# Scaling the rows by 1/rms: from VectorE to ScalarE, in an encoder layer on eight cores

## The chip, the cores and the metric

One Trainium2 chip, eight cores. Each core runs the same program on one of the eight sequences of the batch; the cores exchange nothing. The metric is the device time of the slowest core in microseconds (us). TensorE (PE in the profile), VectorE (DVE), ScalarE (ACT), GpSimd (POOL) and SyncE (SP, which here only issues DMAs) each run their own list of instructions in order; they wait for one another by semaphores.

## The reference

One encoder layer on `x` of 8 x 4096 x 1024 float32. The front of the kernel computes the part up to the attention:

```
n = rms_norm(x, attn_norm_g)              # y = x * rsqrt(mean(x*x) + eps) * g
q, k, v, xr, gr = split(n @ w_in)         # 1024 -> 5 x 512
xc = centred_depthwise_conv(xr)           # width 4 over positions, 512 channels
for both directions:
    r, i = sigmoid(block_diag(xc, w_r)), sigmoid(block_diag(xc, w_i))
    a = exp(-8 * r * softplus(-lam));  u = sqrt(1 - a*a) * (i * xc)
    h = scan(a, u)                        # forward: h[t] = a[t]*h[t-1] + u[t]
y_lru = gelu(gr) * (h_fwd + h_bwd)
```

Behind it come the differential attention with a relative bias, the output projection with a residual, a SwiGLU feed-forward with its own norm, and a final norm. The change touches only the first line, `n`.

## The kernel before

The kernel has a front and a main part. The main part (attention, output projection, feed-forward; a plan of steps written out ahead) starts when the front has ended and is not touched.

The front works through 4096 rows in eight blocks of 512 (`b` = 0 to 7), each of four row tiles of 128 (tile `m` = 4b + s). Every engine has one list written out by hand; the loops of ScalarE, VectorE and SP run two blocks longer than the projections, since the gates of a block come one block later and its scan two blocks later.

The way of a row tile: SP loads it into one of four buffers `xt`. ScalarE sums its squares (`square`, L451). POOL makes 1/rms from the sum (`rstd`, two small operations, L678). VectorE multiplies the 128x1024 tile by it, one factor per row, and writes bfloat16 into one of two buffers `nb` (`scale`, L581). PE transposes it in eight 128x128 pieces (`turn`, L393), VectorE copies the result into `nT` (`take_turned`, L589). When all four tiles of a block are in `nT`, PE can project it. The norm's gain `g` is multiplied into the weights once, by VectorE, in block 0 (`scale_weights`).

PE's list for block b is twenty projections (`project`, L401, idx 0 to 19, eight matmuls each): X (idx 0 to 3), G (4 to 7), K (8 to 11), Q (12 to 15), V (16 to 19), into four rotating PSUM banks. Projection n waits until projection n - 4 has been evicted: VectorE evicts X and K, ScalarE evicts G (with gelu), Q and V. Behind idx 10, 11, 12, 13, 14, 16, 17, 18 PE puts the gate matmuls 0 to 7 of the block before (`gates`, L423; two matmuls each, one bank per matmul), and behind idx 11, 13, 15, 17 the transposes of the four row tiles of the block after.

ScalarE's list: the square roots of block b - 2 (`roots`), the four G evictions, four squares of the next block's tiles, and then, for idx 10 to 19, the Q and V evictions and the gates of block b - 1 (L516 to L520). A gate is a tanh `tr` (L487), a tanh `ti` (L492) and an exponential (L500). `ti` has two buffers: that of gate p waits until VectorE has used that of gate p - 2 (`gated_input`, L604). PE's matmuls of gate p wait for the two tanhs of gate p - 1, which free the two banks.

VectorE's list: four X evictions, one large product for the scan (L553), then for each of four channel groups a scan, a convolution (four operations) and, from the second on, one K eviction; then the last K eviction and the eight gated inputs with the four copies of transposed rows among them. The four scales of a block stand behind the second and the third K eviction (tiles 0 and 1) and behind the first and the second copy of transposed rows (tiles 2 and 3; L646, L658). In front of the loop, tiles 0 to 3 of block 0 are squared by ScalarE, and VectorE alternates scales and copies.

The semaphore `s_nb` counts scales. PE's transposes wait for it, and so do SP's loads of x, four tiles later (L259).

Of the kernel before, what the change touches and what calls it, by code (L numbers as in the profile page):

```python
# [10 lines left out]
ALU = mybir.AluOpType  # L11
AF = mybir.ActivationFunctionType
# [5 lines left out]
NT = T // P  # L18
TB = 512
NB = T // TB  # L20
# [208 lines left out]
COL0 = {"X": 1536, "G": 2048, "K": 512, "Q": 0, "V": 1024}  # L229
GATES_AFTER = {10: 0, 11: 1, 12: 2, 13: 3, 14: 4, 16: 5, 17: 6, 18: 7}  # L230
TURN_AFTER = {11: 0, 13: 1, 15: 2, 17: 3}
XR = 4


# [22 lines left out]
def load_x_first(k, sp, m):  # L257
    if m >= XR:
        sp.wait_ge(k.s_nb, m - XR + 1)  # L259
        sp.wait_ge(k.s_sq, m - XR + 1)  # L260
    sp.dma_start(out=k.xt[m % XR][:], in_=k.x_d[m * P:(m + 1) * P, :]).then_inc(k.d_xt[m % XR], 16)

# [24 lines left out]
def dve_bias(k, dve):  # L287
    for n in range(3):
        dve.wait_ge(k.s_gvm, n + 1)
        dve.tensor_copy(out=k.gv_sb[:, n * 512:n * 512 + gv_cols(n)], in_=k.pg[n % 2][0:NH, 0:gv_cols(n)]).then_inc(k.s_gv, 1)  # L290


def act_bias(k, act):
    act.wait_ge(k.d_gv, 16)
    act.activation(out=k.gv_sb[:], in_=k.gv_sb[:], func=AF.Exp).then_inc(k.s_gvx, 1)
# [96 lines left out]
def pe_front(k, pe):  # L392
    def turn(m):  # L393
        pe.wait_ge(k.s_nb, m + 1)
        if m >= 2:
            pe.wait_ge(k.s_nT, m - 1)
        for j in range(DC):
            t = pe.transpose(out=k.ptr[m % 2][:, j, :], in_=k.nb[m % 2][:, j * P:(j + 1) * P], identity=k.ident[:])  # L398
        t.then_inc(k.s_tr, 1)
# [23 lines left out]
    def gates(b, p):  # L423
        c, d = divmod(p, 2)
        q = 8 * b + p
        if d == 0:
            pe.wait_ge(k.s_xcb, NH * b + c + 1)
        if q:
            pe.wait_ge(k.s_tr_g, 2 * q - 1)
        pe.matmul(k.pg[0][:], lhsT=k.wbd[:, d * 8 + c, :], rhs=k.XCb[:, c, :], start=True, stop=True).then_inc(k.s_gmm, 1)  # L430
        if q:
            pe.wait_ge(k.s_tr_g, 2 * q)
        pe.matmul(k.pg[1][:], lhsT=k.wbd[:, d * 8 + 4 + c, :], rhs=k.XCb[:, c, :], start=True, stop=True).then_inc(k.s_gmm, 1)
# [6 lines left out]
    for b in range(NB + 1):  # L440
        for idx in range(GROUPS):
            if b < NB:
                project(b, idx)
            if b >= 1 and idx in GATES_AFTER:
                gates(b - 1, GATES_AFTER[idx])
            if b + 1 < NB and idx in TURN_AFTER:
                turn(4 * (b + 1) + TURN_AFTER[idx])


def act_front(k, act):  # L450
    def square(m):  # L451
        act.wait_ge(k.d_xt[m % XR], 16 * (m // XR + 1))
        if m:
            act.wait_ge(k.s_sq, m)
        act.activation(out=k.junk[:], in_=k.xt[m % XR][:], func=AF.Square, accum_out=k.stat[:, m:m + 1]).then_inc(k.s_sq, 1)

    def evict(b, idx):
        n = GROUPS * b + idx
        kind, c = KIND[idx // NH], idx % NH
        act.wait_ge(k.s_fil, n + 1)  # L460
        if kind == "G":
            if c == 0 and b >= 2:
                act.wait_ge(k.d_gst, 16 * (b - 1))
            act.activation(out=k.Gb[b % 2][:, c, :], in_=k.pj[n % 4][:], func=AF.Gelu_apprx_tanh).then_inc(k.s_eva, 1)
        elif kind == "Q":
            if c == 0 and b >= 2:
                act.wait_ge(k.d_qst, 16 * (b - 1))
            act.activation(out=k.qst[b % 2][:, c, :], in_=k.pj[n % 4][:], func=AF.Copy, scale=0.125).then_inc(k.s_eva, 1)
        else:
            if c == 0 and b >= 2:  # L470
                act.wait_ge(k.d_vst, 16 * (b - 1))
            act.copy(out=k.vst[b % 2][:, :, c, 0:P], in_=k.pj[n % 4][:].rearrange("p (h d) -> p h d", h=NH)).then_inc(k.s_eva, 1)

    def roots(b):
        for half in range(2):
            act.wait_ge(k.s_a2, 8 * (b + 1))
            rows = slice(half * NH, (half + 1) * NH)
            act.activation(out=k.W[:, rows, :], in_=k.W[:, rows, :], func=AF.Sqrt, scale=-0.25, bias=0.25).then_inc(k.s_root, 1)

    def gates(b, p):  # L480
        c, d = divmod(p, 2)
        q = 8 * b + p
        col = d * 4 + c
        act.wait_ge(k.s_gmm, 2 * q + 1)
        if q >= 2:
            act.wait_ge(k.s_exp, q - 1)
        act.activation(out=k.tr_[q % 2][:], in_=k.pg[0][:], func=AF.Tanh, scale=0.5,  # L487
                       bias=k.cst[:, CC_HB + col:CC_HB + col + 1]).then_inc(k.s_tr_g, 1)
        act.wait_ge(k.s_gmm, 2 * q + 2)
        if q >= 2:  # L490
            act.wait_ge(k.s_ix, q - 1)
        act.activation(out=k.ti_[q % 2][:], in_=k.pg[1][:], func=AF.Tanh, scale=0.5,  # L492
                       bias=k.cst[:, CC_HB + 8 + col:CC_HB + 8 + col + 1]).then_inc(k.s_tr_g, 1)
        act.wait_ge(k.s_tr_g, 2 * q + 1)
        if b:
            if d == 0:
                act.wait_ge(k.s_scan, NH * (b - 1) + c + 1)
            elif c == 0:
                act.wait_ge(k.d_ast, 16 * b)
        act.activation(out=k.A[:, d * NH + c, :], in_=k.tr_[q % 2][:], func=AF.Exp, scale=k.cst[:, CC_CSH + col:CC_CSH + col + 1],  # L500
                       bias=k.cst[:, CC_CSH + col:CC_CSH + col + 1]).then_inc(k.s_exp, 1)

    for m in range(4):
        square(m)
    for b in range(NB + 2):
        if b >= 2:
            roots(b - 2)
        for s in range(4):
            if b < NB:
                evict(b, 4 + s)  # L510
        for s in range(4):
            if b + 1 < NB:
                square(4 * (b + 1) + s)
        if b == 1:
            act_bias(k, act)
        for idx in range(10, GROUPS):  # L516
            if b < NB and idx >= 12:
                evict(b, idx)
            if 1 <= b <= NB and idx in GATES_AFTER:
                gates(b - 1, GATES_AFTER[idx])  # L520


def dve_front(k, dve):
# [54 lines left out]
                conv.link(t)  # L578
        t.then_inc(k.s_xc, 1)

    def scale(m):  # L581
        dve.wait_ge(k.d_xt[m % XR], 16 * (m // XR + 1))
        dve.wait_ge(k.s_rstd, m + 1)
        if m >= 2:
            dve.wait_ge(k.s_tr, m - 1)
        dve.tensor_scalar(out=k.nb[m % 2][:], in0=k.xt[m % XR][:], scalar1=k.stat[:, NT + m:NT + m + 1],  # L586
                          scalar2=None, op0=ALU.mult).then_inc(k.s_nb, 1)

    def take_turned(m):  # L589
        b, s = divmod(m, 4)  # L590
        dve.wait_ge(k.s_tr, m + 1)
        if b >= 2 and s == 0:
            dve.wait_ge(k.s_fil, GROUPS * (b - 1))
        dve.tensor_copy(out=k.nT[b % 2][:, :, s * P:(s + 1) * P], in_=k.ptr[m % 2][:]).then_inc(k.s_nT, 1)

    def scale_weights(kind):

        dve.wait_ge(k.d_win[kind], 32)
        for j in range(DC):
            w = k.win[:, j, COL0[kind]:COL0[kind] + TB]  # L600
            dve.tensor_scalar(out=w, in0=w, scalar1=k.prm[:, PC_G1 + j:PC_G1 + j + 1], scalar2=None,  # L601
                              op0=ALU.mult).then_inc(k.s_win, 1)
# [10 lines left out]

    dve.memset(k.H[:, :, 0:1], 0.0).then_inc(k.s_carry, 1)
    for m in range(4):
        scale(m)
        if m:
            take_turned(m - 1)
    take_turned(3)
    dve_bias(k, dve)  # L620
    scale_weights("X")
    edge_count = 0
    for b in range(NB + 2):
        if b < NB:
            for c in range(4):
                evict(b, c)
        if b == 0:
            scale_weights("G")
            scale_weights("K")
        if b <= NB:  # L630
            edges(b)
            edge_count += 1 if b in (0, NB) else 2
        if b >= 2:
            inputs_of_scan(b - 2)
        if b == 1:
            dve.wait_ge(k.s_edge, edge_count)
        for c in range(4):
            if b >= 2:
                scan(b - 2, c)
            if 1 <= b <= NB:  # L640
                if c == 0:
                    dve.wait_ge(k.s_edge, edge_count)
                convolve(b - 1, c)
            if c >= 1 and b < NB:
                evict(b, 8 + c - 1)
                if b + 1 < NB and c >= 2:  # L646
                    scale(4 * (b + 1) + c - 2)
        if b < NB:
            evict(b, 11)
        if b == 0:  # L650
            scale_weights("Q")
            scale_weights("V")
        for p in range(8):
            if 1 <= b <= NB:
                gated_input(b - 1, p)
            if b + 1 < NB and p % 2 == 1:
                take_turned(4 * (b + 1) + p // 2)
                if p < 5:  # L658
                    scale(4 * (b + 1) + 2 + p // 2)


def cast_pieces(k, pool, first, last):
# [772 lines left out]
```

## Time and profile before

| | |
|---|---|
| median of 3 runs | 2643.71 us (2643.0 to 2647.42) |
| profiled execution | 2641.77 us, span of its slowest core (core 3) 2640.7 us |
| spans of the eight cores | 2629.5 to 2640.7 us |
| busy share: PE, DVE, ACT, POOL | 89%, 50%, 56%, 11% |
| chain that ended last | PE 76%, DVE 9%, issue 7%, ACT 4% |

The span is the time from a core's first to its last instruction. A busy share is an average over the whole span. The front takes the first 500 us or so, a fifth; there PE does not work without gaps, and what a change in the front is worth is read from the front's own timeline.

### The profile page before, as it was taken

How to read it: one execution, taken by the hardware profiler on the slowest of the kernel's cores; microseconds unless marked ns; L12 is line 12 of the kernel's file. 1: busy time of each engine (PE TensorE's matmuls, PEld its weight loads, DVE VectorE, ACT ScalarE, POOL GpSimd, SP SyncE). 2: the span in 40 equal slices, each digit the busy share in tenths (PEclk: the TensorE clock that was granted, in tenths of full speed). 3: DMA queues.
4: the chain of work that ended last, by engine and by line, in shares of the span. 5: the costliest groups of instructions: out<-in, count | busy, mean ns of one | idle time of the engine just before them, and what ended most of it. 6: DMA issues, size and time to landing. Idle time of an engine off the chain costs nothing.

```text
span 2640.7 us, 48941 instructions; the slowest of 8 cores (2629.5 to 2640.7 us)
## 1 busy us (share of the span) xinstructions
PE 2362.7 (89%) x17030; PEld 1230.3 (47%) x17030; DVE 1307.7 (50%) x1803; ACT 1477.6 (56%) x1597; POOL 278.0 (11%) x416
## 2 busy tenths in 40 slices
PE   3988786468899989998999999999999999999898
PEld 1433332235455545554555555545554555555443
DVE  2567775433544354445444544554445443544443
ACT  1566565769556556655665566556655665566210
POOL 1333432200000010001000000100000000000100
PEclk9999898689899999999999999999998999999999
DMA  8367986755545344433553355245533552453152
GB/s 157 96 193 170 183 193 146 198 153 149 167 122 151 96 145 143 149 107 112 156 149 106 108 152 160 95 115 147 146 107 86 157 151 92 124 140 108 65 144 64
DMA packets 319900, 356.53 MB, mean 135 GB/s; under 512 B 15400, under 2 KB 241832, under 8 KB 318672
## 3 DMA queue, kind: packets, MB, share of 16 engines
q1 hardware_dynamic: 312512, 328.22, 43.2%
q0 software_dynamic: 7152, 25.17, 6.6%
q8 instruction: 147, 2.41, 0.4%
q14 instruction: 89, 0.73, 0.1%
HBM read 319.67 MB, written 78.23 MB: 151 GB/s over the span
## 4 chain that ended last, share of the span: by engine, by line
PE 76%; DVE 9%; issue 7%; ACT 4%; POOL 1%; SPq 1%; DMA 1%; DVEq 0%; ACTq 0%; POOLq 0%
PE ps_x L1015 25%; PE ps_o L967 16%; PE ps_x L1021 12%; PE ps_s L954 11%; PE ps_pj L420 6%; PE ps_x L1006 4%; ACT sb_PT L1054 2%; DVE sb_XC L575 2%; DVE sb_H L562 1%; DVE sb_PT L1138 1%; DVE sb_XC L571 1%; PE ps_x L1010 1%; ACT sb_P L1049 1%; DVE sb_kst L538 0%; PE ps_x L954 0%
## 5 line engine op out<-in xcount | busy, mean ns | idle before, releaser
L1054 ACT ACTIVATE sb_PT<-ps_s,sb_farb 128x1024 bf16<-128x1024 f32 x788 | 881.4, 1119 | 608.1 <-PE ps_s L954 607.7
L1015 PE MATMUL ps_x<-sb_n2T,sb_wr 128*128 128x512 bf16 x2816 | 706.8, 385 | 17.7 <-DVE sb_ga L1099 12.0
L967 PEld LDWEIGHTS ps_o<-sb_vr,sb_PT 128*128 128x128 bf16 x8192 | 548.0, 100 | 258.8 <-issue 66.4
L967 PE MATMUL ps_o<-sb_vr,sb_PT 128*128 128x129 bf16 x8192 | 652.6, 224 | 14.7 <-DVE sb_PT L1138 10.7
L954 PE MATMUL ps_s<-sb_qb,sb_kr 64*128 64x512 bf16 x1920 | 383.0, 394 | 73.6 <-ACT sb_PT L1054 40.9
L1015 PEld LDWEIGHTS ps_x<-sb_n2T,sb_wr 128*128 128x128 bf16 x2816 | 236.5, 98 | 352.5 <-issue 145.3
L1099 DVE SCALAR_TENSOR_TENSOR sb_ga<-sb_tg,ps_x 128x512 f32<-128x512 f32 x176 | 120.7, 686 | 465.3 <-ACT sb_tg L1062 465.2
L1021 PE MATMUL ps_x<-sb_wd,sb_actT 128*128 128x512 bf16 x1408 | 348.1, 381 | 0.0
L1138 DVE TENSOR_TENSOR sb_PT<-sb_P,sb_strip 128x1024 bf16<-128x1024 f32 x184 | 224.2, 1224 | 210.1 <-ACT sb_P L1049 109.3
L1049 ACT ACTIVATE sb_P<-ps_s 128x1024 f32<-128x1024 f32 x172 | 176.7, 1028 | 160.3 <-PE ps_s L954 152.7
L420 PE MATMUL ps_pj<-sb_nT,sb_win 128*128 128x512 bf16 x1024 | 241.1, 393 | 20.1 <-DVE sb_win L601 8.6
L1021 PEld LDWEIGHTS ps_x<-sb_wd,sb_actT 128*128 128x128 bf16 x1408 | 118.7, 97 | 163.4 <-issue 54.2
L954 PEld LDWEIGHTS ps_s<-sb_qb,sb_kr 64*128 64x128 bf16 x1920 | 95.9, 93 | 184.6 <-issue 98.1
L420 PEld LDWEIGHTS ps_pj<-sb_nT,sb_win 128*128 128x128 bf16 x1024 | 102.2, 101 | 148.6 <-issue 40.2
L1062 ACT ACTIVATE sb_tg<-ps_x 128x512 f32<-128x512 f32 x176 | 104.1, 592 | 112.6 <-PE ps_x L1015 112.6
L1105 DVE SCALAR_TENSOR_TENSOR sb_hblk<-ps_x,sb_hblk 128x512 f32<-128x512 f32 x64 | 44.1, 690 | 229.1 <-PE ps_x L1021 229.1
L1103 DVE TENSOR_TENSOR sb_actT<-sb_ga,ps_x 128x512 bf16<-128x512 f32 x176 | 120.4, 684 | 17.8 <-PE ps_x L1015 8.3
L1236 POOL TENSOR_SCALAR sb_rs<-sb_var 128x4 f32<-128x4 f32 x32 | 12.2, 383 | 1087.6 <-DVE sb_var L1166 1087.6
L1243 POOL TENSOR_SCALAR sb_rr<-sb_ss 128x1 f32<-128x1 f32 x64 | 17.3, 271 | 814.0 <-DVE sb_junkm L1110 814.0
L1089 DVE TENSOR_TENSOR sb_hblk<-sb_hblk,ps_x 128x512 f32<-128x512 f32 x64 | 43.9, 686 | 88.8 <-PE ps_x L1006 88.8
L398 PE MATMUL ps_ptr<-sb_ident,sb_nb 128*128 128x128 bf16 x256 | 23.1, 244 | 72.0 <-DVE sb_nb L586 72.0
L701 POOL TENSOR_TENSOR sb_W<-sb_A 128x512 f32<-128x512 f32 x64 | 74.5, 1165 | 78.2 <-ACT sb_A L500 76.8
(100 smaller groups left out, 1830.6 us busy)
## 6 DMA issues: line engine op xcount, KB each, us to landing
sb_wr<-w_gate_b SPq DMA_DIRECT2D x88, 512.0 KB, 4.7
sb_wr<-w_up_b SPq DMA_DIRECT2D x88, 512.0 KB, 6.0
sb_vr<-v_s SPq DMA_DIRECT2D x128, 260.0 KB, 4.0
sb_kr<-k_s SPq DMA_DIRECT2D x128, 256.0 KB, 3.2
sb_strip<-gvx_scr SPq DMA_DIRECT2D x32, 576.5 KB, 5.9
sb_xt<-x SPq DMA_DIRECT2D x32, 512.0 KB, 8.2
sb_hblk<-x SPq DMA_DIRECT2D x32, 512.0 KB, 5.1
sb_wr<-w_out_b SPq DMA_DIRECT2D x32, 512.0 KB, 4.8
```

The source lines that it names most:

```text
L420: m = pe.matmul(k.pj[n % 4][:], lhsT=lhs, rhs=rhs, start=(j == 0), stop=(j == DC - 1))
L954: m = pe.matmul(out[:, w, :], lhsT=kc[rows, cols], rhs=k.qb[u % 2][rows, :], start=True, stop=True)
L967: m = pe.matmul(out_region(k, r), lhsT=k.PT[g % NPT][:, w, s * P:(s + 1) * P], rhs=vc[:, kt % KT_CHUNK, 0:129], start=(kt == 0 and r % 3 = ...
L1006: m = pe.matmul(bank(k, g), lhsT=lhs, rhs=slot[:].rearrange("p (e n) -> p e n", e=4)[:, e % 4, :], start=(e == 0), stop=(e == DC - 1))
L1015: m = pe.matmul(bank(k, g), lhsT=slot[:].rearrange("p (j n) -> p j n", j=DC)[:, j, cols], rhs=k.n2T[:, j, :], start=(j == 0), stop=(j == D ...
L1021: m = pe.matmul(bank(k, g), lhsT=k.actT[:, f, g.a * P:(g.a + 1) * P], rhs=k.wd[:, f, g.b * TB:(g.b + 1) * TB], start=(f == 0), stop=(f == ...
L1049: act.activation(out=k.P32[n % 2][:], in_=src, func=AF.Exp).then_inc(k.s_p, 1)
L1054: act.activation(out=k.PT[g % NPT][:], in_=src, func=AF.Exp, bias=k.farb[:, h, side:side + 1]).then_inc(k.s_p, 1)
L1062: act.activation(out=k.tg[m % 2][:], in_=bank(k, g), func=AF.Tanh, scale=0.5).then_inc(k.s_tanh, 1)
L1099: dve.scalar_tensor_tensor(out=k.ga[:], in0=k.tg[m % 2][:], scalar=1.0, in1=bank(k, g), op0=ALU.add, op1=ALU.mult).then_inc(k.s_free, 1)
L1103: dve.tensor_tensor(out=k.actT[:, g.a, :], in0=k.ga[:], in1=bank(k, g), op=ALU.mult).then_inc(k.s_free, 1)
L1138: dve.tensor_tensor(out=k.PT[g % NPT][:], in0=k.P32[NEAR_BEFORE[g] % 2][:], in1=k.strip[u % 2][:, J:J - TB:-1].unsqueeze(1).to_broadcast([ ...
```

## The change

The function `scale` moves from VectorE's list into ScalarE's. VectorE's `tensor_scalar` becomes an `activation` with the function Copy and the per-row factor as its scale operand. It waits for 1/rms and for the transposes that free the buffer; the wait for the loaded tile goes. In the loop, the scales of tiles 0 and 1 of the next block stand ahead of gates 0 and 1, those of tiles 2 and 3 behind the evictions of idx 14 and 16 and ahead of gates 4 and 5. In front of the loop, scale m - 1 stands behind square m, and the last scale behind that. VectorE's copies of transposed rows stay where they were. PE's, POOL's and SP's lists are not edited.

```diff
+SCALE_BEFORE = {10: 0, 11: 1, 14: 2, 16: 3}
...
+    def scale(m):
+        act.wait_ge(k.s_rstd, m + 1)
+        if m >= 2:
+            act.wait_ge(k.s_tr, m - 1)
+        act.activation(out=k.nb[m % 2][:], in_=k.xt[m % XR][:], func=AF.Copy,
+                       scale=k.stat[:, NT + m:NT + m + 1]).then_inc(k.s_nb, 1)
+
     for m in range(4):
         square(m)
+        if m:
+            scale(m - 1)
+    scale(3)
...
         for idx in range(10, GROUPS):
             if b < NB and idx >= 12:
                 evict(b, idx)
+            if b + 1 < NB and idx in SCALE_BEFORE:
+                scale(4 * (b + 1) + SCALE_BEFORE[idx])
             if 1 <= b <= NB and idx in GATES_AFTER:
                 gates(b - 1, GATES_AFTER[idx])
...
-    def scale(m):
-        dve.wait_ge(k.d_xt[m % XR], 16 * (m // XR + 1))
-        dve.wait_ge(k.s_rstd, m + 1)
-        if m >= 2:
-            dve.wait_ge(k.s_tr, m - 1)
-        dve.tensor_scalar(out=k.nb[m % 2][:], in0=k.xt[m % XR][:], scalar1=k.stat[:, NT + m:NT + m + 1],
-                          scalar2=None, op0=ALU.mult).then_inc(k.s_nb, 1)
...
     for m in range(4):
-        scale(m)
-        if m:
-            take_turned(m - 1)
-    take_turned(3)
+        take_turned(m)
...
                 evict(b, 8 + c - 1)
-                if b + 1 < NB and c >= 2:
-                    scale(4 * (b + 1) + c - 2)
...
                 take_turned(4 * (b + 1) + p // 2)
-                if p < 5:
-                    scale(4 * (b + 1) + 2 + p // 2)
```

## Rows read from the trace of the kernel before

**Rows 1.** Spans of two cores and their mean granted TensorE clock.
```profile
core 3: 2640.7 us, clock 0.953
core 5: 2638.9 us, clock 0.957
```

**Rows 2.** Timeline, core 3, PE: start us, duration us, line, tiles, [idle before <-releaser].
```profile
137.40 19.15 PE L420 MATMUL ps_pj<-sb_nT,sb_win 128*128 128x512 bf16 x88 [1.41 <-DVE sb_nT L594]
...
165.75 1.01 PE L398 MATMUL ps_ptr<-sb_ident,sb_nb 128*128 128x128 bf16 x8 [6.61 <-DVE sb_nb L586]
...
174.14 0.38 PE L433 MATMUL ps_pg<-sb_XCb,sb_wbd 128*128 128x512 bf16 x1 [1.99 <-ACT sb_ti L492]
...
400.67 19.15 PE L420 MATMUL ps_pj<-sb_nT,sb_win 128*128 128x512 bf16 x88 [1.41 <-DVE sb_nT L594]
...
435.74 0.58 PE L433 MATMUL ps_pg<-sb_XCb,sb_wbd 128*128 128x512 bf16 x1 [4.79 <-ACT sb_ti L492]
```

**Rows 3.** Timeline, core 5, PE: the starts of blocks 2 and 7.
```profile
136.64 19.15 PE L420 MATMUL ps_pj<-sb_nT,sb_win 128*128 128x512 bf16 x88 [1.40 <-DVE sb_nT L594]
...
396.58 19.15 PE L420 MATMUL ps_pj<-sb_nT,sb_win 128*128 128x512 bf16 x88 [1.40 <-DVE sb_nT L594]
```

**Rows 4.** Timeline, core 3, ScalarE in block 2.
```profile
169.93 0.60 ACT L468 ACTIVATE sb_qst<-ps_pj 128x512 bf16<-128x512 f32 x1 [7.75 <-PE ps_pj L420]
...
173.31 0.69 ACT L492 ACTIVATE sb_ti<-ps_pg,sb_cst 128x512 bf16<-128x512 f32 x1 [2.20 <-DVE sb_IX L611]
...
174.60 0.58 ACT L468 ACTIVATE sb_qst<-ps_pj 128x512 bf16<-128x512 f32 x1
...
176.93 0.60 ACT L468 ACTIVATE sb_qst<-ps_pj 128x512 bf16<-128x512 f32 x1
177.41 0.70 ACT L487 ACTIVATE sb_tr<-ps_pg,sb_cst 128x512 bf16<-128x512 f32 x1
...
179.26 0.63 ACT L468 ACTIVATE sb_qst<-ps_pj 128x512 bf16<-128x512 f32 x1
...
186.96 0.69 ACT L492 ACTIVATE sb_ti<-ps_pg,sb_cst 128x512 bf16<-128x512 f32 x1
```

**Rows 5.** Timeline, core 3, VectorE in block 2: the first two scales.
```profile
164.50 1.00 DVE L586 TENSOR_SCALAR sb_nb<-sb_xt,sb_stat 128x1024 bf16<-128x1024 f32 x1
...
171.00 0.77 DVE L586 TENSOR_SCALAR sb_nb<-sb_xt,sb_stat 128x1024 bf16<-128x1024 f32 x1
```

**Rows 6.** Groups by line: count | busy us, mean ns | idle before, releaser.
```profile
L1054 ACT ACTIVATE sb_PT<-ps_s,sb_farb 128x1024 bf16<-128x1024 f32 x788 | 881.4, 1119 | 608.1 <-PE ps_s L954 607.7
```

**Rows 7.** Timeline, core 3, all engines ahead of block 0.
```profile
32.08 1.06 ACT L455 ACTIVATE sb_junk<-sb_xt 128x1024 bf16<-128x1024 f32 x1
...
33.33 1.06 ACT L455 ACTIVATE sb_junk<-sb_xt 128x1024 bf16<-128x1024 f32 x1
...
37.02 0.75 DVE L586 TENSOR_SCALAR sb_nb<-sb_xt,sb_stat 128x1024 bf16<-128x1024 f32 x1 [6.11 <-POOL sb_stat L683]
...
40.97 0.75 DVE L586 TENSOR_SCALAR sb_nb<-sb_xt,sb_stat 128x1024 bf16<-128x1024 f32 x1
...
50.11 8.57 PE L420 MATMUL ps_pj<-sb_nT,sb_win 128*128 128x512 bf16 x32 [2.77 <-DVE sb_win L601]
```

**Rows 8.** Stretches, core 3: length, busy us per engine (instructions), granted clock, DMA share, GB/s.
```profile
226.80:229.70 2.90, 2.90 (x11) 1.05 (x9) 2.90 (x4) 2.22 (x4) 1.61 (x2) 0.58 1.10 221
435.70:438.70 3.00, 2.96 (x8) 1.11 (x9) 1.27 (x2) 2.95 (x5) 1.04 (x1) 0.50 0.20 66
```

**Rows 9.** Timeline, core 3, block 0: an eviction and a transpose.
```profile
84.83 0.60 ACT L468 ACTIVATE sb_qst<-ps_pj 128x512 bf16<-128x512 f32 x1 [1.28 <-PE ps_pj L420]
...
86.30 0.61 PE L398 MATMUL ps_ptr<-sb_ident,sb_nb 128*128 128x128 bf16 x8
```

**Rows 10.** Timeline, core 3, ScalarE in block 1: first and last tanh of its gates.
```profile
116.03 0.66 ACT L487 ACTIVATE sb_tr<-ps_pg,sb_cst 128x512 bf16<-128x512 f32 x1
...
134.99 0.69 ACT L492 ACTIVATE sb_ti<-ps_pg,sb_cst 128x512 bf16<-128x512 f32 x1
```

## The prediction

> **What bounds the kernel now.** I read the span of each core first, then the shares of the chain that ended last, then the front (the first half millisecond) engine by engine in order of time; nothing after it is touched, except that it starts when the front ends. Core 3 sets the time with 2640.7 us, core 5 has 2638.9 [rows 1]; the profiled execution is 2641.77, so 1.07 us lie around the span, and it is 1.94 us under the median of 2643.71.
>
> In the front a block of 512 rows has a period. On core 3 the five blocks b = 2 to 6 take from 137.40 to 400.67 us, 263.27 us [rows 2]; on core 5 they take 396.58 - 136.64 = 259.94 us, 51.99 each [rows 3]. Most cores look like core 5. The 3.33 us by which core 3 is longer lie in two of its blocks.
>
> The reader should see three waits of PE in a block. At the first transpose PE stands 6.61 us until VectorE's first scaled row tile; at the second matmul of gate 3 (at 174.14) it stands 1.99 us for ScalarE's second tanh of gate 2 [rows 2]; at the start of the next block it stands 1.41 us for the last copy of transposed rows [rows 2]. That tanh itself waits 2.20 us for VectorE's first gated input [rows 4], as both tanh buffers are in use. VectorE reaches it only after four scans, four convolutions, the K evictions and two of the scales. So the first half of a block is VectorE's, and the 6.61 us at the transpose are a stall in front of another stall: PE could not pass gate 3 sooner anyhow. From there on PE and ScalarE share the path: ScalarE's second tanh of gate 7 (186.96) releases the last gated input, then the last copy, then PE's next block, and that short way does not change.
>
> **What the change removes: VectorE.** Two scales lie ahead of the first gated input: 1.00 and 0.77 us long [rows 5], less about 0.08 each by which neighbours overlap: 1.6 us. Bounds: twice the shorter (1.4) and twice the longer (2.0). The tanh of gate 2 so starts at 171.7 instead of 173.31. The other two scales of a block lie where VectorE waits for ScalarE: nothing. VectorE's removed wait on the loaded rows is implied by the wait on 1/rms. The step issues no DMA. Its semaphore also releases loads of x on SP: the last load of a block will wait for the fourth scale and so go out later than now; behind it on SP stands only the V store, which waits for the block's last eviction, later still, and those rows are squared only after eight projections of the next block (8 x 1.73 us): nothing.
>
> **What it adds: ScalarE.** A scale is an ACTIVATE of 128x1024 float32 with one per-row operand. The nearest row is the exponential with a per-row bias, 1119 ns [rows 6]; the square of the same input without such an operand takes 1.06 us [rows 7]. I take 1.12 long and 1.03 until the next one starts; bounds 0.96 and 1.12.
>
> *Scales 0 and 1 of a block* come ahead of gates 0 and 1. ScalarE later stands idle for 7.75 us before its first Q eviction [rows 4]; 2.06 us of work and a wait of under 1 us for POOL's 1/rms lie inside that. Behind the waiting scale stand the gates 0 and 1, and PE behind them waits as much longer there, but still ahead of the tanh of gate 2. Nothing; without the cover, up to 3 us a block.
>
> *Scales 2 and 3* come after the gated-input wait, where ScalarE is close to full. Its work from the second tanh of gate 2 to the second tanh of gate 7, from [rows 4]: 1.29 (that tanh and its exponential, 173.31 to 174.60), four times an eviction with a gate at 2.33 (176.93 to 179.26), two bare evictions at 0.48 (176.93 to 177.41), a tanh at 0.57: 12.1 us, in 13.65 us (186.96 - 173.31), so 1.5 us are idle. With two scales it is 14.2 us plus what idle time is left.
>
> The clock sets that. PE now comes to gate 3 with a shorter stall ahead of it and then waits there: VectorE hands over K eviction 1 at 164.5 (where the removed scale began [rows 5]), projection 13 takes 1.73 (19.15 us for 88 matmuls [rows 2], 8 of them), so PE stands from 166.6 to 172.5, 5.9 us. In the last block, which has no scales, a stall of 4.79 us at the same matmul [rows 2] is followed by a granted clock of 0.50, that is 1.2 GHz, for 435.7 to 438.7 us [rows 8]. Today the low clock meets the transpose and projection 12 and is hidden behind gate 3's wait; then it meets projection 14, which ScalarE must evict. I take 3.3 us at half clock, 1.6 us lost: from 172.5 gate 3, the transpose (now after it, with its data ready) and projection 14 end at 176.5, evicted from 176.75. ScalarE would be free at 171.7 + 1.29 + 2.33 = 175.3: idle 1.4. Then eviction 14, scale 2, gate 4, eviction 15 (0.48 + 1.03 + 1.85 + 0.48) to 180.6; projection 16 ends at 176.5 + 0.43 + 1.73 + 0.45 + 1.73 = 180.8, evicted from 181.1: idle 0.5. The second tanh of gate 7 starts at 171.7 + 14.2 + 1.9 = 187.8 instead of 186.96. **A block of 51.99 becomes 52.9, five of them +4.5 us**; against core 3's own 263.27 only +1.2.
>
> By the Trainium skill (TensorE: Matmul & The Clock Gate, part 1, on the clock gate), a PE left idle falls to the lower clock and gets the higher one back only after sustained work, by a watch that runs free of the kernel. Stalls of 6.61 and 4.79 us ahead of a low clock agree with the first half. By the second half, where the low stretch lies shifts from block to block, which is the second rival.
>
> *Before the loop.* Today ScalarE does four squares 1.25 apart [rows 7], and VectorE scales as POOL delivers, the first at 37.02, the fourth done at 40.97 + 0.75 = 41.72. In the new order scale 0 stands between squares 1 and 2 and waits for POOL, which is late (VectorE waited 6.11 us for it [rows 7]) because it first issues weight loads. So: scale 0 at 37.02, square 2 at 38.05, scale 1 at 39.3, square 3 at 40.3, scale 2 at 41.55, scale 3 at 42.6, done 43.75 to 43.95: **+2.1 us** (bounds 1.5 and 2.5). What follows is a chain without slack: last transpose, bias matmuls, VectorE's copies and its scaling of the X weights, for which PE waits 2.77 us [rows 7].
>
> *Block 0.* Scale 2 follows the eviction that starts at 84.83: 84.83 + 0.48 + 1.12 = 86.43, where the transpose ran at 86.30 [rows 9]; scale 3 likewise. **+0.4 us** (0 to 0.6).
>
> *Block 1* has no scans, so VectorE holds nobody up and frees nothing. ScalarE goes from gate 0 at 116.03 to the second tanh of gate 7 at 134.99 [rows 10], 18.96 us. Its work there is seven gates at 1.85, seven evictions at 0.48, a tanh: 17.0. Four scales make it 21.1, and a little waiting for PE stays: 21.3. **+2.3 us** (bounds 1.5, three scales in the idle time, and 4.1, all four added). Blocks 7 and later have no scale.
>
> **Sum.** 2.1 + 0.4 + 2.3 = 4.8 us, and 4.5 for the five blocks: 9.3 us on a core like core 5, whose 2638.9 becomes 2648.2; core 3 gets 4.8 + 1.2 = 6.0 and 2646.7. Core 5 would then be the slowest: 2648.2 + 1.07 = 2649.3 profiled, and with 1.94 to the median **2651 us**, 0.28% slower. Its own range is 2647 to 2656. Two tenths of a percent (5.3 us) is about what a measurement here can tell from no change.
>
> **Rivals.**
> - *Clock stays up after gate 3* (0.18). The stall is in pieces now. Then the 1.9 us of idle time go, a block is 51.0, five give back 5.0 us against 4.8 us added: core 5 keeps 2639, about 2642. Against it: the stall of 4.79 us was enough in the last block.
> - *A second low stretch in every block* (0.14). Core 3 has one at 226.8 to 229.7 us (granted 0.58) [rows 8], in the second half of block 3, and pays 3.33 / 2 = 1.67 us for it; the new order has many short PE waits. Five times 1.67 more: about 2660. The trace shows it in only two of five blocks of core 3 and none on core 5.
> - *ScalarE has room, and VectorE's gain counts* (0.06), the faster side. The place is gates 3 to 7, the price two scales against 1.5 us of idle time; it decides for this if a scale takes under 0.75 us. Then a block loses 1.6 to 2.0: five times -1.8 plus 4.8 is -4.2 on core 5, 2634.7, and the run ends near 2638. Against it: no ACTIVATE of this size took under 1 us.
> - *The copy with a per-row factor brings its own table load* (0.02): some 1.3 us ahead of each scale and again ahead of the next tanh, well over 2670. The copying evictions between tanh and exponential have none today.
>
> **How the numbers follow.** Forecast 0.60. Of it about 0.43 lies above 2649.0 and 0.17 below. Slower by over 0.2%: 0.43 + 0.14 + 0.02 = 0.59; within: 0.17 + 0.18 = 0.35; faster: 0.06. The range runs from the first rival to the second, 2641 to 2660; left out are the faster side, the table loads and the edges of both rivals, just under 0.2.
>
> **What would show it.** In the changed trace: scale 1.12 us on ScalarE; the tanh of gate 2 some 34.3 us into the block rather than 35.9; PE's wait for scaled rows gone and one of 5 to 6 us at gate 3 in its place, with 0.50 granted after it; ScalarE without a gap from eviction 14 to gate 7 except about 0.5 us; blocks of 52.9; the first projection at 52.2 rather than 50.11. A block under 51.5, or a low clock that is not on projection 14, makes the forecast wrong; so does a scale under 0.9 us.

## The result, and the profile after

The changed kernel takes 2660.09 us (median of five runs, lowest 2659.45), the kernel before 2644.68 over its five: a ratio of 1.0057, with an interval from 1.0044 to 1.0070. It is 15.4 us slower, where 7.3 (2651 against 2643.71) was forecast. One of the five runs of the changed kernel took 2885.88 us in a slower state of the chip, with a lower granted clock on one die, and is left out of the ratio. The profiled execution took 2664.95 us and its slowest core is again core 3; beside it stands core 5, as in [rows 1]:

```profile
core 3: 2663.9 us, clock 0.959
...
core 5: 2646.7 us, clock 0.964
```

PE of core 3 answers to [rows 2] (timeline: start, duration, line, tiles, idle before and its releaser):

```profile
52.28 9.83 PE L421 MATMUL ps_pj<-sb_nT,sb_win 128*128 128x512 bf16 x32 [2.77 <-DVE sb_win L606]
...
146.11 19.15 PE L421 MATMUL ps_pj<-sb_nT,sb_win 128*128 128x512 bf16 x88 [1.87 <-DVE sb_nT L599]
...
169.17 0.61 PE L399 MATMUL ps_ptr<-sb_ident,sb_nb 128*128 128x128 bf16 x8
...
181.63 0.59 PE L434 MATMUL ps_pg<-sb_XCb,sb_wbd 128*128 128x512 bf16 x1 [6.05 <-ACT sb_ti L493]
182.01 1.06 PE L399 MATMUL ps_ptr<-sb_ident,sb_nb 128*128 128x128 bf16 x8
182.86 3.62 PE L421 MATMUL ps_pj<-sb_nT,sb_win 128*128 128x512 bf16 x8
...
187.13 2.14 PE L421 MATMUL ps_pj<-sb_nT,sb_win 128*128 128x512 bf16 x8
...
200.79 19.15 PE L421 MATMUL ps_pj<-sb_nT,sb_win 128*128 128x512 bf16 x88 [1.54 <-DVE sb_nT L599]
...
419.33 19.15 PE L421 MATMUL ps_pj<-sb_nT,sb_win 128*128 128x512 bf16 x88 [1.54 <-DVE sb_nT L599]
```

Read it from the top. The transpose at 169.17 waits for nothing: the stall of 6.61 us for scaled rows is gone. The stall now stands at the second matmul of gate 3, 6.05 us, as forecast, and what follows it is slow: eight transposes in 1.06 us instead of 0.61, projection 14 (182.86) in 3.62 us where eight matmuls at full clock take 1.89. The block lasts 200.79 - 146.11 = 54.68 us, and the five from 146.11 to 419.33 take 273.22, where [rows 2] give 263.27.

The stretches behind the stall, core 3 (length, busy us of PE, PEld, DVE, ACT, POOL with instructions, granted clock, DMA share, GB/s), answer to [rows 8]:

```profile
181.60:184.30 2.70, 2.67 (x13) 1.67 (x14) 1.21 (x3) 2.70 (x5) 1.04 (x1) 0.50 1.03 269
184.30:187.00 2.70, 2.70 (x8) 0.91 (x6) 1.00 (x2) 0.65 (x2) 1.04 (x1) 0.50 0.74 187
187.20:200.70 13.50, 11.50 (x63) 5.25 (x61) 3.97 (x6) 12.02 (x19) 3.90 (x4) 0.98 0.45 117
```

The granted clock is 0.50, that is 1.2 GHz, for both halves of 181.6 to 187.0, and soon after it is up for the rest of the block: it is still 0.50 for 187.40 to 187.60 and 0.95 for 187.60 to 187.80. That is one low stretch in which PE works for 6.0 us (181.63 to 187.6), not the 3.3 that the prediction took. In the second half of it ScalarE is busy for 0.65 of 2.70 us. Its own timeline, core 3, block 2, answers to [rows 4]:

```profile
166.50 1.15 ACT L508 ACTIVATE sb_nb<-sb_xt,sb_stat 128x1024 bf16<-128x1024 f32 x1 [0.96 <-POOL sb_stat L681]
...
180.80 0.69 ACT L493 ACTIVATE sb_ti<-ps_pg,sb_cst 128x512 bf16<-128x512 f32 x1 [5.92 <-DVE sb_IX L616]
...
186.58 0.60 ACT L469 ACTIVATE sb_qst<-ps_pj 128x512 bf16<-128x512 f32 x1 [2.05 <-PE ps_pj L421]
187.08 1.14 ACT L508 ACTIVATE sb_nb<-sb_xt,sb_stat 128x1024 bf16<-128x1024 f32 x1
188.12 0.68 ACT L488 ACTIVATE sb_tr<-ps_pg,sb_cst 128x512 bf16<-128x512 f32 x1
...
191.59 0.59 ACT L473 CAST sb_vst<-ps_pj 128x512 bf16<-128x512 f32 x1 [1.03 <-PE ps_pj L421]
...
198.34 0.73 ACT L493 ACTIVATE sb_ti<-ps_pg,sb_cst 128x512 bf16<-128x512 f32 x1
```

A scale takes 1.13 to 1.15 us, and the next instruction starts 1.04 us after it (187.08 to 188.12); the tanh behind it has no table load. The tanh of gate 2 starts 180.80 - 146.11 = 34.69 us into the block (before: 173.31 - 137.40 = 35.91). From it to the tanh of gate 7 are 17.54 us (before 13.65), and in them ScalarE waits twice for PE's projections: 2.05 us ahead of eviction 14 and 1.03 ahead of eviction 16.

Over all eight cores, between the projections that open the blocks (means, us):

| | first projection | block 0 | block 1 | blocks 2 to 6 | block 7 starts |
|---|---|---|---|---|---|
| before | 49.12 | 45.45 | 43.62 | 260.95 | 399.14 |
| after | 51.67 | 47.26 | 46.19 | 272.05 | 417.17 |
| difference | +2.55 | +1.81 | +2.57 | +11.10 | +18.03 |

The mean span of the cores rises by 16.2 us (2634.9 to 2651.1), so the time up to the start of block 7 (+18.03) has more than all of it, and about 1.9 us come back behind that.

### The profile page after: what moved, and what is told of

It reads as the page before. It is cut to its first block, busy times and chain, and to the rows that moved or that the text cites. A ratio compares the mean times of both kernels' runs of the same rounds, so it can differ in the third digit from the quotient of the medians.

```text
span 2663.9 us, 48909 instructions; the slowest of 8 cores (2643.6 to 2663.9 us)
## 1 busy us (share of the span) xinstructions
PE 2364.4 (89%) x17030; PEld 1227.0 (46%) x17030; DVE 1279.4 (48%) x1771; ACT 1508.8 (57%) x1629; POOL 272.6 (10%) x416
## 3 DMA queue, kind: packets, MB, share of 16 engines
q8 instruction: 147, 2.41, 0.4%
## 4 chain that ended last, share of the span: by engine, by line
PE 75%; DVE 8%; issue 7%; ACT 5%; DMA 2%; SPq 1%; POOL 1%; DVEq 0%; ACTq 0%; POOLq 0%
PE ps_x L1013 24%; PE ps_o L965 15%; PE ps_x L1019 12%; PE ps_s L952 11%; PE ps_pj L421 6%; PE ps_x L1004 4%; ACT sb_PT L1052 2%; DVE sb_XC L588 2%; DVE sb_H L575 1%; DVE sb_PT L1136 1%; DMA sb_vr<-v_s 1%; DVE sb_XC L584 1%; ACT sb_P L1047 1%; ACT sb_ti L493 1%; PE ps_x L1008 0%
## 5 line engine op out<-in xcount | busy, mean ns | idle before, releaser
L616 DVE SCALAR_TENSOR_TENSOR sb_IX<-sb_ti,sb_XC 128x512 bf16<-128x512 bf16 x64 | 48.1, 761 | 92.6 <-ACT sb_ti L493 92.6
```

## Experiments

After the result two theories stood. **A**: a block is longer because the low clock is exposed: gate 3's wait is now PE's only long one, so the slow stretch falls on projections that ScalarE must evict. **B**: a block is longer because ScalarE's loaded half got 2.1 us of scales, whatever the clock. Where scales are divided between ScalarE and VectorE, each scale also waits for the one before it. The diffs are cut to the lines that matter (`...` marks a gap); e1 to e4 stand against the changed kernel, e5 and e6 against e4, e7 against e6. "Blocks" are blocks 2 to 6 of all eight cores, 40 in each trace.

**e1: only scales 0 and 1 of a block on ScalarE, in its idle part.** The first four scales, ahead of the loop, are VectorE's again.

```diff
-SCALE_BEFORE = {10: 0, 11: 1, 14: 2, 16: 3}
+SCALE_BEFORE = {10: 0, 11: 1}
 # VectorE, behind take_turned in the gated inputs
+                if p < 5:
+                    scale(4 * (b + 1) + 2 + p // 2)
```

> Only the first two scales of a block (tiles 0 and 1) go to ScalarE, where they fill idle time; tiles 2 and 3 and the four ahead of the loop stay on VectorE. Theory A, the low clock moved onto the path: VectorE reaches its first gated input earlier, PE waits some 6 us at gate 3 instead of 6.6 us at the transpose, the granted clock falls to 0.50 there, and projection 14 and what follows run slow where ScalarE waits for them. Then blocks 2 to 6 are about 53.6 us, longer than the 51.97 of before, although ScalarE's loaded half got nothing. Theory B, ScalarE's added work in the second half of a block is the cause: without scales 2 and 3 there, a block is 51.97 less the 1.2 us that VectorE's chain gained, 50.8 us. First projection at 50.1 to 50.4 us in both.

PE of core 3, blocks 3 and 4:

```profile
233.06 0.59 PE L434 MATMUL ps_pg<-sb_XCb,sb_wbd 128*128 128x512 bf16 x1 [6.00 <-ACT sb_ti L493]
...
234.29 3.62 PE L421 MATMUL ps_pj<-sb_nT,sb_win 128*128 128x512 bf16 x8
...
286.71 0.59 PE L434 MATMUL ps_pg<-sb_XCb,sb_wbd 128*128 128x512 bf16 x1 [5.99 <-ACT sb_ti L493]
...
287.94 3.01 PE L421 MATMUL ps_pj<-sb_nT,sb_win 128*128 128x512 bf16 x8
```

Blocks take 52.0 to 53.7 us and core 3's alternate, 53.66 with a projection 14 of 3.62 us and 52.44 with one of 3.01; the five of a core take 264.56 us in the mean (before 260.95). So a block gets longer though ScalarE's loaded half got nothing and VectorE was relieved of two scales ahead of gate 2. From the tanh of gate 2 to that of gate 7 it takes 14.9 to 16.5 us with the work of before, where 35 of the 40 blocks of before take 13.6 to 13.7. That is A's sign; the size is under A's 53.6, since the low stretch is shorter in about every other block. The whole kernel took 2651.01 us in one run, beside 2642.82 for the kernel before.

**e2: only scales 2 and 3 on ScalarE, in its loaded part.**

```diff
-SCALE_BEFORE = {10: 0, 11: 1, 14: 2, 16: 3}
+SCALE_BEFORE = {14: 2, 16: 3}
 # VectorE, behind the K evictions
+                if b + 1 < NB and c >= 2:
+                    scale(4 * (b + 1) + c - 2)
```

> Only scales 2 and 3 of a block go to ScalarE, into its loaded half; 0 and 1 and the four ahead of the loop stay on VectorE. Theory A: PE's long wait stays at the first transpose, the low clock stays hidden behind the wait at gate 3, and two scales of 1.04 us meet 1.5 us of idle time: blocks 2 to 6 of 52.5 to 53.0 us. Theory B: the added work explains all that was lost, 54.65 less 51.97 plus the 1.2 us that VectorE's chain does not gain here: blocks of 55 to 56 us.

PE of core 0, block 2:

```profile
168.40 1.01 PE L399 MATMUL ps_ptr<-sb_ident,sb_nb 128*128 128x128 bf16 x8 [6.60 <-DVE sb_nb L600]
...
176.79 0.38 PE L434 MATMUL ps_pg<-sb_XCb,sb_wbd 128*128 128x512 bf16 x1 [1.45 <-ACT sb_ti L493]
...
177.47 1.89 PE L421 MATMUL ps_pj<-sb_nT,sb_win 128*128 128x512 bf16 x8
```

The stall is back at the transpose, the low clock falls on that and on projection 12, which gate 3's wait hides, and projection 14 runs at full clock. Still 36 of the 40 blocks take 53.1 to 53.5 us: the loaded half has its own price, 1.1 to 1.5 us for two scales, just above A's 52.5 to 53.0 and far from B's 55. The other four take 54.7 to 55.1, and they are the four in which projection 14 is slow (3.16 to 3.23 us instead of 1.89). So what the change costs has more than one cause. The whole kernel took 2652.67 us.

**e3: only the four scales ahead of the loop on ScalarE.**

```diff
-SCALE_BEFORE = {10: 0, 11: 1, 14: 2, 16: 3}
+SCALE_BEFORE = {}
```

> Only the four scales ahead of the loop go to ScalarE. Both theories: first projection 1.9 us later against the first square (52.0 to 52.3 on the slowest core). Blocks 2 to 6 as before, 51.97 or 53.66. Open is block 0, which was 3.65 us longer in the changed kernel: if the later start alone moves where the low clock ends, the X projections again take about 9.8 us (8.57 before) and the G and K projections 15.4 (13.97); if the loop's scales did it, they take 8.6 and 14.0.

The first projection starts at 50.99 in the mean (before 49.12), +1.9 us, on no core as late as the 52.0 to 52.3 expected (50.56 to 51.17); blocks 1 to 6 are those of before (43.72 for block 1 and 261.13 for the five, in the means). The whole kernel took 2645.97 us. The first projections of block 0 on cores 1 and 2 (two views):

```profile
51.16 9.78 PE L421 MATMUL ps_pj<-sb_nT,sb_win 128*128 128x512 bf16 x32 [2.76 <-DVE sb_win L618]
```
```profile
51.13 8.54 PE L421 MATMUL ps_pj<-sb_nT,sb_win 128*128 128x512 bf16 x32 [2.77 <-DVE sb_win L618]
```

The same 32 matmuls, started at the same time, take 9.78 or 8.54 us. They do so in the kernel before as well (8.40 to 9.51 by core). So how much of block 0 runs at the low clock differs from core to core in one kernel; the mean of block 0 here is 45.87, against 45.45.

**e4: the change, with PE kept busy in gate 3's wait.** The eight transposes of row tile 1 move ahead of gate 3's second matmul and are done twelve times over; each repeat writes the same data to the same place.

```diff
+        if p == 3 and b + 2 < NB:
+            turn(4 * (b + 2) + 1, WARM)       # WARM = 12
         if q:
             pe.wait_ge(k.s_tr_g, 2 * q)
...
-            if b + 1 < NB and idx in TURN_AFTER:
+            if b + 1 < NB and idx in TURN_AFTER and (b == 0 or idx != 13):
```

> The changed kernel, with the transposes of tile 1 moved ahead of the second matmul of gate 3 and done twelve times over (the same data into the same bank), so that PE works through its wait of 6 us there. Theory A: the granted clock stays at 1.00 there, projection 14 takes 1.9 us instead of 3.6, ScalarE's waits of 2.05 and 1.03 us ahead of evictions 14 and 16 all but go, and blocks 2 to 6 are 51.3 to 52.2 us instead of 54.65. Theory B: the waits come from the banks and ScalarE's own load, the clock is beside the point, and blocks stay above 54 us.

PE of core 1, its slowest, block 3, and the stretch behind the wait:

```profile
203.83 19.15 PE L423 MATMUL ps_pj<-sb_nT,sb_win 128*128 128x512 bf16 x88 [1.53 <-DVE sb_nT L603]
...
233.15 5.52 PE L401 MATMUL ps_ptr<-sb_ident,sb_nb 128*128 128x128 bf16 x96
239.37 0.38 PE L438 MATMUL ps_pg<-sb_XCb,sb_wbd 128*128 128x512 bf16 x1 [0.69 <-ACT sb_ti L497]
239.58 1.89 PE L423 MATMUL ps_pj<-sb_nT,sb_win 128*128 128x512 bf16 x8
...
255.72 19.15 PE L423 MATMUL ps_pj<-sb_nT,sb_win 128*128 128x512 bf16 x88 [1.54 <-DVE sb_nT L603]
```
```profile
239.40:242.00 2.60, 2.58 (x12) 1.17 (x13) 1.10 (x3) 2.60 (x5) 1.04 (x1) 1.00 0.74 226
```

The granted clock is 1.00 where the changed kernel has 0.50, projection 14 takes 1.89 us, and all 40 blocks of the eight cores take 51.87 to 52.02 us. ScalarE carries all four scales in them. So with PE at work in the wait, and tile 1's transposes out of the way behind it, a block with all four scales is what it was (51.97), and 54.6 - 51.9 = 2.7 us of a settled block, 2.5 in the mean over cores, go with the wait left empty. The whole kernel gained little here (2657.29 us in one run): block 1 has no such wait to fill, so the repeats stand in its way and it takes 50.8 us on most cores instead of 46.2.

**e5: the same place, but the transposes done once.** It tells the clock from the position.

```diff
-WARM = 12
+WARM = 1
```

> Control for the run before (e4_warm): the transposes of tile 1 stand ahead of the second matmul of gate 3 as there, but are done once, so PE still stands idle for some 5.5 us. Theory A (the low clock behind PE's idle time): the clock falls again, projection 14 again takes over 3 us, and blocks 2 to 6 keep most of their 54.65 us; only the transposes' own 0.85 us at the low clock leave that place: 53.8 to 54.7 us. Theory C, that the place of the transposes and not the clock made the gain of e4_warm: 51.9 to 52.5 us.

PE of core 0, blocks 2 and 3:

```profile
174.75 0.61 PE L401 MATMUL ps_ptr<-sb_ident,sb_nb 128*128 128x128 bf16 x8
180.97 0.59 PE L438 MATMUL ps_pg<-sb_XCb,sb_wbd 128*128 128x512 bf16 x1 [5.62 <-ACT sb_ti L497]
181.36 3.62 PE L423 MATMUL ps_pj<-sb_nT,sb_win 128*128 128x512 bf16 x8
...
235.61 3.17 PE L423 MATMUL ps_pj<-sb_nT,sb_win 128*128 128x512 bf16 x8
```

The clock still falls, and blocks take 52.2 to 54.3 us, 266.95 for five. Of the 12.5 us by which five blocks differ between the change (272.05) and e4 (259.54), the place alone gives 5.1 and the repeats 7.4. The place was worth more than A gave it: eight transposes at half clock no longer stand between gate 3 and projection 14, and 16 of the 40 low stretches are shorter (projection 14 in 3.0 to 3.2 us). So "the clock costs 2.5" holds for the wait left empty with work behind it, not for the clock by itself: that part is 1.5 a block.

**e6: e4 without its known losses.** The scales ahead of the loop are VectorE's, the repeats start with block 2, the first that has the wait; four scales on ScalarE in every block.

```diff
-        if p == 3 and b + 2 < NB:
+        if p == 3 and 1 <= b and b + 2 < NB:
...
-            if b + 1 < NB and idx in TURN_AFTER and (b == 0 or idx != 13):
+            if b + 1 < NB and idx in TURN_AFTER and (b < 2 or idx != 13):
```

> All four scales of a block on ScalarE, the four ahead of the loop back on VectorE, the twelvefold transposes only from block 2 on. Theory A: first projection as before, block 0 some 0.4 to 1.0 us and block 1 some 2.5 us longer, blocks 2 to 6 of 51.9 us as before: 3 to 3.5 us over before in all, ratio 1.001 to 1.0015, of the 15.4 us that the change lost. Theory B, ScalarE's added work: most of the loss of blocks 2 to 6 stays, ratio 1.004 or more.

Ratio to the kernel before 1.000, interval 0.998 to 1.0021; blocks of 51.87 to 52.37 us, five of them 260.33 (before 260.95). With PE kept busy, the blocks with four scales on ScalarE cost no more than those of before, and the whole kernel moves by less than the interval can tell. Block 1 keeps its price, 46.36 against 43.62, and the trace has block 7 start 3.5 us later than before (402.64 against 399.14 in the means), as A expected.

**e7: e6 with only scales 0 and 1 on ScalarE, from block 2 on.**

```diff
-SCALE_BEFORE = {10: 0, 11: 1, 14: 2, 16: 3}
+SCALE_BEFORE = {10: 0, 11: 1}
-            if b + 1 < NB and idx in SCALE_BEFORE:
+            if 2 <= b and b + 1 < NB and idx in SCALE_BEFORE:
```

> Only scales 0 and 1 on ScalarE, only in the loop from block 2 on; everything else on VectorE as before, with the twelvefold transposes from block 2 on. Theory A: VectorE's 1.2 us come off and the clock stays up, so blocks 2 to 6 are 50.7 to 50.8 us instead of 51.97 or 53.66, blocks 0 and 1 as before: 6 us less on most cores, a ratio of 0.9975 to 0.998. Theory B, where the clock is beside the point: as e1_first_two, blocks of 52.4 to 53.7 us, no faster than before.

PE of core 2, its slowest, block 2:

```profile
143.06 19.15 PE L423 MATMUL ps_pj<-sb_nT,sb_win 128*128 128x512 bf16 x86 [1.40 <-DVE sb_nT L612]
...
172.42 5.52 PE L401 MATMUL ps_ptr<-sb_ident,sb_nb 128*128 128x128 bf16 x96
178.82 1.89 PE L423 MATMUL ps_pj<-sb_nT,sb_win 128*128 128x512 bf16 x8 [0.87 <-ACT sb_ti L497]
...
193.55 6.63 PE L423 MATMUL ps_pj<-sb_nT,sb_win 128*128 128x512 bf16 x30 [1.40 <-DVE sb_nT L612]
```

Ratio 0.995, interval 0.9924 to 0.9976: faster than the kernel before, and than the change. Blocks take 193.55 - 143.06 = 50.49 us (a little under the 50.7 to 50.8 expected; the last of them up to 52.9 on some cores, where PE stands still inside projection 14 for up to 2.45 us and the profile shows nothing that it waits for), and block 7 starts at 392.55 in the mean, 6.6 us sooner than before. Of the 1.5 us by which a block is shorter than before, 1.2 are VectorE's gain: the tanh of gate 2 starts 34.70 us into a block in the mean, before 35.92. The changed kernel has that gain too (34.73). The other 0.3 lie between the tanhs of gates 2 and 7. Scales 2 and 3 on ScalarE take 1.4 back (51.9 in e4 against 50.5). So a settled block of the changed kernel adds up: 51.97 - 1.5 (to e7) + 1.4 (to e4) + 2.7 (to the wait left empty) = 54.6. The repeats without any scale moved were not tried.

## Why the prediction missed the size

The forecast had the sign, the place of the new stall and the operation that pays for it. It missed the size: 2660.1 lies above its own range (2647 to 2656) and at the edge of the whole one.

| step | forecast | measured |
|---|---|---|
| a scale on ScalarE, length, next start | 1.12, 1.03 us | 1.13 to 1.15, 1.04 |
| ahead of the loop | +2.1 | +2.55 in the mean of the change's own trace, +2.2 on core 3; +1.9 in e3 |
| block 0 | +0.4 | +1.0 on the shortest core, +1.8 in the mean |
| block 1 | +2.3 | +2.6 |
| five blocks, core 5's as the base | +4.5 | +12.1 (259.94 to the mean of 272.05) |

**The scale and what hides it: right.** The first two scales end long before the wait of 5.92 us at 180.80, which ends on VectorE, and cost nothing; e7 has them too, with blocks of 50.5. ScalarE's work from the tanh of gate 2 to that of gate 7 is 17.54 - 2.05 - 1.03 = 14.5 us, forecast 14.2.

**Ahead of the loop: right.** Squares and scales of core 3 stand in turn, as forecast from [rows 7]; the first scale waits for POOL, those behind it for little or nothing:

```profile
37.30 1.15 ACT L508 ACTIVATE sb_nb<-sb_xt,sb_stat 128x1024 bf16<-128x1024 f32 x1 [3.77 <-POOL sb_stat L681]
...
42.75 1.15 ACT L508 ACTIVATE sb_nb<-sb_xt,sb_stat 128x1024 bf16<-128x1024 f32 x1 [0.16 <-POOL sb_stat L681]
```

**Block 0: too small**, by 0.6 us on the shortest core. The rest of its +1.8 can't be put on the change: e3 has both short and long ones by core, as the kernel before has.

**VectorE's gain: 1.22 us instead of 1.6** (1.19 in the mean over the 40 blocks). Two scales are gone from ahead of the gated input, but VectorE now comes to the last convolution while POOL still multiplies (it squares the decay). VectorE and POOL after (core 3, two views), and VectorE before, the same operations:

```profile
173.21 1.53 DVE L575 TENSOR_TENSOR_SCAN sb_H<-sb_A,sb_H,sb_W 128x512 f32<-128x512 f32 x1
174.66 1.19 DVE L584 TENSOR_SCALAR sb_XC<-sb_XT,sb_prm 128x512 f32<-128x512 f32 x1
...
179.53 1.77 DVE L616 SCALAR_TENSOR_TENSOR sb_IX<-sb_ti,sb_XC 128x512 bf16<-128x512 bf16 x2
```
```profile
173.62 1.95 POOL L699 TENSOR_TENSOR sb_W<-sb_A 128x512 f32<-128x512 f32 x1
```
```profile
165.42 2.06 DVE L562 TENSOR_TENSOR_SCAN sb_H<-sb_A,sb_H,sb_W 128x512 f32<-128x512 f32 x1
167.40 0.52 DVE L571 TENSOR_SCALAR sb_XC<-sb_XT,sb_prm 128x512 f32<-128x512 f32 x1
...
172.29 1.52 DVE L611 SCALAR_TENSOR_TENSOR sb_IX<-sb_ti,sb_XC 128x512 bf16<-128x512 bf16 x2
```

The scan gets 0.53 us shorter, the convolution's first operation 0.67 longer and the two gated inputs 0.25 longer: 0.39 us together, which is what the gain lacks. The convolution's first operation depends on that neighbour throughout: in the two traces the 184 of them that no POOL operation touches take 0.51 to 0.55 us; all 56 that start during this multiplication of POOL's (48 after, 8 before) take 1.19 and end 0.28 to 0.29 us behind its end. That the gated input and the scan follow POOL in the same way is argued from the overlap; no run took POOL's operation away. By the Trainium skill (GPSIMD Engine Reference, section 8, Key points) GpSimd shares its SBUF interfaces with VectorE and contends with some of its instructions; an operation of 0.52 us that takes 1.19 beside one of POOL agrees.

**The step that failed: the length of the exposed low clock.** The prediction took one stretch of 3.3 us at half clock from the last block and priced it at 1.9 us of idle time on ScalarE (1.4 ahead of eviction 14, 0.5 ahead of 16). It was 6.0 us, and the idle time 3.08 (2.05 and 1.03). So of the 1.8 us by which this block is longer than the 52.9 of the forecast, 1.2 are this wait, 0.4 VectorE's smaller gain, and the rest ScalarE's own 14.5 instead of 14.2. (A small slip goes the other way: 187.8 less 137.40, and 2.41 from there to the next block, is 52.8.) The last block's stretch was a poor sample: e1 and e5 have long and short ones (projection 14 in 3.62 us, or in 3.01 and 3.17), in e1 behind waits of the same length, 6.00 and 5.99 us.

The kernel before had shown what a low clock at this place costs. Five of its 40 blocks take 53.65 to 53.67 us instead of 51.97, and in these five alone projection 14 is slow, 2.97 to 3.25 us; core 3, PE, block 3:

```profile
226.12 0.38 PE L433 MATMUL ps_pg<-sb_XCb,sb_wbd 128*128 128x512 bf16 x1 [2.38 <-ACT sb_ti L492]
...
226.79 3.15 PE L420 MATMUL ps_pj<-sb_nT,sb_win 128*128 128x512 bf16 x8
```

This is the stretch of 226.8 to 229.7 us in [rows 8]. The prediction kept it for its second rival, as one more stretch in the second half of a block, though it lies on projection 14 and costs 1.7 us by itself.

Among the rivals, "a second low stretch in every block" has the right time, 2660, by luck: its mechanism is wrong, as there is one stretch, and behind it the clock is 0.98 to the block's end. "Clock stays up" did not happen, but e4 and e6 made it happen: a block is 51.9 then, not 51.0, as the tanh of gate 2 comes 0.4 us later than forecast (34.73 against 34.3) and from there to the tanh of gate 7 it takes 14.7 us, not 14.2. "ScalarE has room" is false, as scales 2 and 3 cost 1.1 to 1.5 us (e2).

By the Trainium skill (TensorE: Matmul & The Clock Gate, section "HAM oscillation — how this bites in real kernels") a wait of PE inside a loop can bring the clock down in each round, so that the cost is paid as often as the loop turns. The trace agrees: in all 40 blocks of the changed kernel projection 14, behind gate 3's wait, takes 2.58 to 3.62 us instead of 1.89. In e4, whose 96 transposes fill the wait, it takes 1.89 in all 40.

**Open.** The blocks of all cores settle near 54.6 us: five cores are there at once (54.59 to 54.71), three drift from 53.0 to 54.5, and projection 14 with them, from 2.6 us in the first of these blocks to 3.62 from the third on. In e1 and e5 long and short blocks are mixed instead. Why the low stretch keeps the same place in the one and not in the other was not tried.

## What to carry to other kernels

A stall that stands in front of another stall may be sheltering the work behind it: take it away and the low clock can move to work that somebody waits for, as it did here, so price the removed wait by what PE does after the next one. A wait of PE that can't be removed can be filled with a harmless repeat of work whose data are there; here it was worth 1.5 us of a 54-us block beside 1.0 for doing those transposes sooner. Work moved to another engine was free here only in that engine's idle part: with PE kept busy, two of the four scales on ScalarE made a block 1.5 us shorter, and the other two cost 1.4.

## What was not expected of the hardware

The low stretch after waits of equal length differs: projection 14 takes 3.62 or 3.01 us behind 6.00 and 5.99 us (e1), and 2.59 to 3.62 over the 40 blocks of e1, all behind 5.99 to 6.01. And at the start of the first projections the row of the granted clock shows 1.00 where PE does nine or ten matmuls in 3.72 us, some 0.4 us each, against 0.22 in a block (19.15 us for 88); core 3, after:

```profile
52.20:56.00 3.80, 3.72 (x9) 1.35 (x10) 0.04 (x1) 0.00 (x0) 0.00 (x0) 1.00 1.14 203
```

These are durations of the low clock under a row that shows the high one. So a single row of the granted clock is best read together with the durations beside it.
